# An encoder layer on eight cores: state matmuls, bias products, a weight scaling and slab stores at other places in the order

## The chip, the cores and the metric

The kernel runs on the eight cores of one Trainium2 chip, as one program with different data. It is written by hand: five programs, one for each engine (TensorE does the matmuls, VectorE, ScalarE and GpSimd the rest, SyncE issues most DMAs), tied together by semaphores. Each engine works through its list in order. The metric is the device time of the slowest core in microseconds. Every core computes alone; nothing is exchanged.

## What is computed

One layer of a streaming encoder: adaLN modulation from a small vector, one input projection, a matrix-memory group (mLSTM, four heads) and a banded attention group (eight heads), an output projection with a gate, and a feed-forward part. Cut to what matters here:

```python
sh1, sc1, ga1, sh2, sc2, ga2 = split(silu(c) @ w_ada + b_ada, 6)
h = rmsnorm(x, g_norm1) * (1 + sc1) + sh1
mq, mk, mv, mo, mi, mf, aq, ak, av = split(h @ w_in)
# per chunk of tokens: m_new is the running maximum, b the summed forget gates
c_new = exp(b_end + m - m_new) * c + einsum('s,sd,sv->dv', w_src, kc, vc)
h_m = rmsnorm(mlstm_out, g_mlstm_out) * sigmoid(mo)
x = x + ga1 * (concat(h_m, attn) @ w_out)
x = x + ga2 * (relu(h2 @ w_up) ** 2 @ w_down)      # h2 from rmsnorm(x, g_norm2), sc2, sh2
```

The prompt has four sequences of 8192 tokens. Two cores share one: each computes the output of 4096 tokens. Both run the first half once more without output, only for the state `c` with which the second half begins (on the core of the first half this pass has zeros as input and its result is multiplied by a flag). Each core also has one sample sequence of 32 tokens.

## The kernel before

**Start.** GpSimd's queue brings `w_ada` in twelve slabs of 512 columns through four buffers, and between these the parts of `w_in` and `w_out`, all cast to bf16 on the way. The modulation vectors come from small matmuls, `mod(j)`, one per slab; VectorE adds the bias in `mod_add(j)`, which also frees their PSUM bank.

**Prefix** (the pass for the state; `for t in range(NPT)`, eight tiles of 512 tokens, about 21 us each). In tile `t` TensorE makes four key blocks (`pkv(t, b, C_K, ...)`, 8 matmuls of 512 columns for 128 tokens) and four value blocks (`C_V`), with the gates' sums between them (`pgates_a`, `_b`, `_c`), the gate product and norm sums of the next tile (`pz`, `n1p`), and at the end the state matmuls, `pstate(t)`: 16 matmuls over the tile's keys and values. VectorE writes keys and values to SBUF (`pre_k`, `pre_v`: `Kp4`, `vx4`, one set, overwritten by each tile), and adds the state to `Chat` (`pre_chat`). ScalarE scales and squares x. The shift part of the modulation enters as a bias: `bias(...)` multiplies the shift vector by a part of `w_in`, 16 matmuls, once for keys, for values (`bvr`, 512 columns, in tile 2) and for the attention keys and values (`bar`, 256 columns, in tile 5). The last two are read only behind the prefix.

**PSUM.** All results go to eight banks in turn. `ring(key, rel, val)` takes the next one and waits until the semaphore that frees its last user has come; `ring2` takes two that are a pair. An operation that is put elsewhere so gives every later one another bank.

**Blocks** (`for k in range(NBLK + 6)`). Block 0 is the sample, blocks 1 to 32 are 128 tokens each. Blocks 1 to 3 (`early_step`) run with hardly any feed-forward work between them; from block 3 on TensorE works on feed-forward groups of an earlier tile in the gaps (`ffn(k, x)`), first for tile 0 (the sample and block 1) until block 5, then for the others. x of block `k + 2` comes through two buffers `xb`; ScalarE squares it early in block `k` (`sq1`), ahead of the casts of block `k`'s queries and keys.

**Feed-forward slabs.** `w_up` and `w_down` are 16 slabs of 1 MB in bf16. Every core keeps a bf16 copy of them in its own DRAM (`wup_s`, `wdn_s`), from which all later tiles load. Slabs 0 to 5 are cast into SBUF, used there for tile 0, and stored from there. Slabs 6 to 15 are cast from DRAM to DRAM by GpSimd's queue (`keep_slab`, 40 DMAs), issued behind the loads of slabs 4 and 5, and these wait for `p_pkv` and `p_stp`, that is for the last state matmuls and the attention-key product behind them. For tile 0, slabs 6 to 15 are then loaded by SyncE (`load_slab(0, i)`, L1806), each behind its cast (`st_w`, counted for two slabs together) and behind the use of its buffer.

**SyncE's list** in the blocks, for each `k`: load x of block `k + 3` (L1794; from block 3 on it waits until VectorE has read the buffer), in `k == 0` the six stores (L1835, each pair waits for its load), and the slab loads due.

**VectorE in block 0**: behind `mix` come `gammas(1, ...)` (the gains of the second norm), the copy of the sample's `n`, the scaling of the first four parts of `wout` by `g_mlstm_out`, and then the gates of block 1 (`gates_z(1)`).

Of the kernel before, what the change touches and what calls it, by code (L numbers as in the profile page):

```python
# [9 lines left out]
ALU = mybir.AluOpType  # L10
# [5 lines left out]
TS = 32  # L16
# [14 lines left out]
def build_program(NM, NP):  # L31
# [31 lines left out]
    with es:  # L63
# [168 lines left out]
        def tensor_program(e):  # L232
# [336 lines left out]
            for t in range(NPT):  # L569
                nxt = t + 1 < NPT  # L570
                mods = MODS.get(t, [])
                if t > 0:
                    for b in range(4):
                        pkv(t, b, C_K, "pk", "d_kp4", "p_kp4")
                        if b == 1:
                            pgates_a(t)
                        else:
                            for j in mods:
                                mod(j, (0, 0, 1, 3)[b], (1, 0, 3, 4)[b])
                        if b == 2:  # L580
                            pgates_b(t)
                if not nxt:
                    n1(ni(0), TS)
                for b in range(4):
                    pkv(t, b, C_V, "pv4", "d_vp", "p_vp")
                    if b == 0:
                        pgates_b(0) if t == 0 else pgates_c(t)
                    if t == 0 and b == 1:
                        pgates_c(0)
                    if nxt and b in (1, 2):  # L590
                        pz(t + 1, 2 * b - 2, 2 * b)
                    if nxt and b == 2:
                        n1p(t + 1, 0, 2)
                if t == 2:
                    bias(ring(("bv",), "d_bias", 5), lambda kc: win[:, kc, C_V:C_V + 512], 512)
                if t == 5:
                    e.wait_ge(S("ld_wr"), 16)
                    bias(ring(("ba",), "d_bias", 6), lambda kc: win[:, kc, C_AK:C_AK + 256], 256)
                if nxt:
                    n1p(t + 1, 2, 4)  # L600
                    pstate(t)

            n1(ni(1), 128)
# [3 lines left out]
            mu_rep()  # L607
            pstate(NPT - 1)
# [477 lines left out]
        def vector_program(e):  # L1086
# [68 lines left out]
            def pre_k(t, b):  # L1155
                e.wait_ge(S("p_kp4"), 4 * t + b + 1)
                if b == 0:
                    e.wait_ge(S("a_rsp"), 2 * t + 2)
                stt(Kp4[b], bank(place[("pk", t, b)]), rst[t % 2][:, b:b + 1], bkr, ALU.mult, ALU.add, "d_kp4")
# [319 lines left out]
            for t in range(NPT):  # L1479
# [22 lines left out]
                pre_m(t)  # L1502
                pre_k(t, 3)
# [4 lines left out]
                for j in MODS.get(t, []):  # L1508
                    mod_add(j)
# [14 lines left out]
                if t == 2:  # L1524
                    e.wait_ge(S("p_bias"), 3)
                    cp(bvr, bank(place[("bv",)]), "d_bias")
# [5 lines left out]
                if t == 5:  # L1532
                    e.wait_ge(S("p_bias"), 4)
                    cp(bar, bank(place[("ba",)])[:, 0:256], "d_bias")

            gates_z(0)
            cp(BM[0:4, :], mu[:, :], "d_bm")
            pre_chat(NPT - 1)
            gates_nf(0)
            e.wait_ge(S("p_pkv"), 1)  # L1540
# [59 lines left out]
            for k in range(NBLK + 6):  # L1600
# [55 lines left out]
                if k == 0:  # L1656
                    e.wait_ge(S("d_mod"), 10)
                    gammas(1, gn2T, 32)
                    e.wait_ge(S("d_chat"), 1)
                    cp(nvec[:], ChatS[:, :, 128], "d_nv")  # L1660
                    e.wait_ge(S("ld_wout"), 16)
                    for h in range(4):
                        ts(wout[:, h, :], wout[:, h, :], gmo[:, h:h + 1], ALU.mult, "d_wout" if h == 3 else None)
# [117 lines left out]
        def sync_program(e):  # L1781
# [47 lines left out]
            for k in range(NBLK + 6):  # L1829
                if k + 3 <= NBLK:  # L1830
                    load_xb(k + 3)
                if k == 0:
                    for i in range(6):
# [134 lines left out]
```

## Time and profile before

| | |
|---|---|
| device time, three runs | 1908.19, 1791.53, 1899.47 us (median 1899.47) |
| the profiled execution | 1789.31 us, spans of its cores 1775.2 to 1787.8 us |
| TensorE busy | 1670.9 us, 93% of the span |
| VectorE, ScalarE, GpSimd busy | 56%, 44%, 6% |
| chain that ended last | TensorE 80%, DMA 6%, issue 4%, ScalarE 4%, VectorE 4% |

The page cuts the span into 40 slices of 44.7 us. The first is the start, slices 2 to 5 hold the prefix, up to about 240 us; in slices 6 to 8 the blocks begin, and from the ninth or tenth on TensorE is at 9 tenths or more. A wait in a list is idle time of the engine named first, put down to what ended it; where many instructions stand on one line, as with helpers, the tile names tell them apart. Names ending in a number lose it: `sb_fs` is each of three buffers. A DMA's row on SyncE or GpSimd is its issue, and landing is counted from there.

### The profile page before, as it was taken

What the parts mean: (1) busy time and instruction counts of PE and PEld (TensorE: products, weight loads), DVE (VectorE), ACT (ScalarE), POOL (GpSimd) and SP (SyncE); (2) the same over time, 40 slices, a digit from 0 to 9 for tenths busy, and PEclk for the clock granted to TensorE, in tenths of its full rate; (3) what the DMA queues carried; (4) which work ended last, traced back from release to release, by engine and by line L of the source; (5) the groups of instructions that cost most, each with busy time, mean ns of one, the idle gap of its engine ahead of it and who ended that gap; (6) DMA issues with size and microseconds to landing.
All of it is one profiled execution on the core that took longest, in us unless ns stands there. A gap on an engine that the chain in (4) does not pass through costs nothing.

```text
span 1787.8 us, 39210 instructions; the slowest of 8 cores (1775.2 to 1787.8 us)
## 1 busy us (share of the span) xinstructions
PE 1670.9 (93%) x13786; PEld 1009.2 (56%) x13786; DVE 1004.8 (56%) x2842; ACT 786.2 (44%) x1520; POOL 99.7 (6%) x186
## 2 busy tenths in 40 slices
PE   3599977789999999999999999999999999999999
PEld 1355545577666655555555555555555555555444
DVE  2366655676666665566556655565566656644311
ACT  2366433564553454345534553455335533542220
POOL 2201041000000000000000000000000000000100
PEclk9699977899999999999999999999999999999999
DMA  9999889997324533352235223533353334223644
GB/s 186 215 205 203 190 148 206 121 200 221 122 107 143 189 107 110 130 174 98 98 130 176 105 106 131 177 107 107 130 177 107 107 131 165 96 95 118 184 161 136
DMA packets 54524, 260.12 MB, mean 146 GB/s; under 512 B 6208, under 2 KB 10464, under 8 KB 31936
## 3 DMA queue, kind: packets, MB, share of 16 engines
q1 hardware_dynamic: 28752, 190.48, 32.7%
q0 software_dynamic: 24864, 65.96, 19.1%
q8 instruction: 117, 1.92, 0.4%
q10 hardware_dynamic: 720, 1.18, 0.2%
q14 instruction: 71, 0.58, 0.1%
HBM read 271.47 MB, written 34.48 MB: 171 GB/s over the span
## 4 chain that ended last, share of the span: by engine, by line
PE 80%; DMA 6%; issue 4%; ACT 4%; DVE 4%; POOL 1%; DVEq 0%; ACTq 0%; another core or an unknown queue 0%; SPq 0%; POOLq 0%
PE psp L548 24%; PE psp L535 21%; PE psp L268 15%; PE psp L516 6%; PE psp L383 6%; DMA sb_h2T<-w_ada 3%; DMA sb_xb<-xmb 3%; ACT sb_PmA L720 2%; DMA sb_uT<-w_up 1%; ACT sb_uT L720 1%; PE psp L484 1%; PE psp L496 1%; PE psp L506 1%; PE psp L318 1%; DVE sb_PmA L1108 1%
## 5 line engine op out<-in xcount | busy, mean ns | idle before, releaser
L548 PE MATMUL psp<-sb_uT,sb_fs 128*128 128x512 bf16 (+2 forms) x2176 | 467.6, 364 | 0.0
L535 PE MATMUL psp<-sb_h2T,sb_fs 128*128 128x512 bf16 (+1 forms) x2048 | 459.2, 373 | 0.0
L548 PEld LDWEIGHTS psp<-sb_uT,sb_fs 128*128 128x128 bf16 x2176 | 201.8, 98 | 194.6 <-issue 2.9
L535 PEld LDWEIGHTS psp<-sb_h2T,sb_fs 128*128 128x128 bf16 x2048 | 192.3, 98 | 192.2 <-issue 3.2
L1098 DVE SCALAR_TENSOR_TENSOR sb_xr<-psp,sb_modT,sb_xr 128x128 f32<-128x128 f32 (+2 forms) x329 | 121.7, 419 | 261.8 <-PE psp L516 135.0
L720 ACT ACTIVATE sb_uT<-psp 128x512 bf16<-128x512 f32 (+3 forms) x292 | 161.6, 556 | 220.7 <-PE psp L535 220.2
L268 PE MATMUL psp<-sb_win,sb_hT 128*128 128x512 bf16 (+3 forms) x1056 | 231.8, 364 | 12.7 <-ACT sb_PmA L720 9.2
L1088 DVE TENSOR_TENSOR sb_uT<-sb_uT 128x512 bf16<-128x512 bf16 (+2 forms) x288 | 112.7, 395 | 181.0 <-ACT sb_uT L720 178.2
L268 PEld LDWEIGHTS psp<-sb_win,sb_hT 128*128 128x128 bf16 (+1 forms) x1056 | 103.0, 100 | 118.9 <-issue 28.9
L720 ACT ACTIVATE sb_sq<-sb_xr 128x1024 f32<-128x1024 f32 x46 | 94.9, 2064 | 125.9 <-DVE sb_rs L1108 81.8
L268 PE MATMUL psp<-sb_win,sb_uT 128*128 128x512 bf16 (+1 forms) x520 | 125.9, 389 | 11.9 <-DMA sb_win<-w_k 6.0
L383 PE MATMUL psp<-sb_hT,sb_win 128*128 128x128 bf16 (+1 forms) x2112 | 126.4, 218 | 1.3 <-DVE sb_GA L1088 1.0
L383 PEld LDWEIGHTS psp<-sb_hT,sb_win 128*128 128x128 bf16 x2112 | 119.8, 98 | 9.0 <-issue 2.8
L516 PEld LDWEIGHTS psp<-sb_PmA,sb_wout 128*128 128x128 bf16 x1856 | 108.4, 98 | 12.4
L516 PE MATMUL psp<-sb_PmA,sb_wout 128*128 128x128 bf16 x1856 | 113.1, 219 | 0.0
L720 ACT ACTIVATE sb_Eo<-psp 128x512 f32<-128x512 f32 (+1 forms) x66 | 39.4, 597 | 161.2 <-PE psp L268 161.2
L720 ACT ACTIVATE sb_PmA<-psp,sb_rks 128x512 bf16<-128x512 f32 (+1 forms) x130 | 87.1, 676 | 18.2 <-PE psp L484 18.0
L1765 POOL DMA_DIRECT2D ym<-sb_xr x56 | 30.4, 543 | 1156.5 <-DVE sb_xr L1098 1134.3
L268 PEld LDWEIGHTS psp<-sb_win,sb_uT 128*128 128x128 bf16 x520 | 49.2, 101 | 63.6 <-issue 17.8
L1108 DVE TENSOR_REDUCE sb_rs<-sb_sq 128x128 f32<-128x1024 f32 (+1 forms) x63 | 75.5, 1198 | 10.3 <-ACT sb_sq L720 10.2
L720 ACT ACTIVATE sb_sq<-sb_xb 128x1024 f32<-128x1024 f32 x32 | 66.1, 2066 | 7.3 <-DMA sb_xb<-xmb 7.3
L720 ACT ACTIVATE sb_kT<-psp 128x512 bf16<-128x512 f32 (+1 forms) x33 | 19.4, 586 | 107.1 <-PE psp L383 107.1
(241 smaller groups left out, 1856.4 us busy)
## 6 DMA issues: line engine op xcount, KB each, us to landing
sb_fs<-wdn_s SPq DMA_DIRECT2D x68, 1024.0 KB, 5.8
sb_fs<-wup_s SPq DMA_DIRECT2D x66, 1024.0 KB, 5.8
sb_xr<-xp SPq DMA_DIRECT2D x8, 2048.0 KB, 14.4
sb_xb<-xmb SPq DMA_DIRECT2D x32, 512.0 KB, 6.3
ym<-sb_xr POOLq DMA_DIRECT2D x56, 256.0 KB, 5.3
sb_xr<-xm POOLq DMA_DIRECT2D x12, 1024.0 KB, 7.5
sb_fs<-w_ada POOLq DMA_DIRECT2D x36, 256.0 KB, 24.2
wdn_s<-w_down POOLq DMA_DIRECT2D x32, 256.0 KB, 96.0
```

The lines of the kernel that those rows point to most:

```text
L268: i = e.matmul(pb[0:T, 0:ncols], lhsT=src[:, kc, :], rhs=win[:, kc, c0:c0 + ncols], start=(kc == 0), stop=(kc == KC - 1))
L318: i = e.matmul(pb[:, 0:ncols], lhsT=shb[:, part, kc:kc + 1].to_broadcast([128, 128]), rhs=w(kc), start=(part == 0 and kc == 0), stop=(part ...
L383: i = e.matmul(pb[:, h * 128:h * 128 + T], lhsT=win[:, kc, c0 + h * 128:c0 + (h + 1) * 128], rhs=hTk(k)[:, kc, :], start=(kc == 0), stop=( ...
L484: i = e.matmul(o, lhsT=kTs[ks][r0:r0 + 64, kv, 0:Tb], rhs=qTs[r0:r0 + 64, 2 * kv:2 * kv + 2, 0:T], start=True, stop=True)
L516: i = e.matmul(pb[:, cc * 128:cc * 128 + T], lhsT=wout[:, kc, c * 128:(c + 1) * 128], rhs=mix_of(k)[:, kc, 0:T], start=(kc == 0), stop=(kc ...
L535: m = e.matmul(pb[:, 0:N], lhsT=slab_of(f, i)[:, kc, (s % 4) * 128:(s % 4 + 1) * 128], rhs=h2_of(f)[:, kc, :], start=(kc == 0), stop=(kc = ...
L548: m = e.matmul(pb[:, 0:N], lhsT=w[:, j, :], rhs=u_of(f)[:, j, :], start=(j == 0), stop=(j == 31))
L720: i = e.activation(out=out, in_=in_, func=func, **kw)
L1088: i = e.tensor_tensor(out=out, in0=a, in1=b, op=op)
L1098: i = e.scalar_tensor_tensor(out=out, in0=a, scalar=s, in1=b, op0=op0, op1=op1)
L1108: e.tensor_reduce(out=out, in_=a, axis=AX.X, op=op).then_inc(S(sem), 1)
L1765: e.dma_start(out=ym_d[u, c], in_=xr[u % 2][:, c, :]).then_inc(S("st_ya" if c < 4 else "st_yb"), 16)
```

## The change

Five things are put elsewhere, and one wait is added.

- TensorE: `pstate(t - 1)` stands behind the first key block of tile `t`, no longer at the end of tile `t - 1`. VectorE's first key write of tile `t` then waits for it (`p_stp`).
- TensorE: a modulation piece is made in two halves, behind key blocks 0 and 2 (before: one quarter, two, one, behind blocks 0, 2 and 3). VectorE's `mod_add` stands ahead of its fourth key write instead of behind it and a reduction. The sample's norm sum `n1(0)` stands behind the first value block of tile 7.
- TensorE: the bias product for values follows the prefix, the one for attention keys and values `mu_rep`, in the other half of that bank. VectorE's copies follow.
- VectorE: the second gains and the scaling of `wout` are in tile 7 of the prefix.
- SyncE: three slab stores stand in `k == 1` and three in `k == 2`, each behind that block's x load.

```diff
@@ tensor_program
                         pkv(t, b, C_K, "pk", "d_kp4", "p_kp4")
+                        if b == 0:
+                            pstate(t - 1)
                         if b == 1:
                             pgates_a(t)
-                        else:
+                        if b in (0, 2):
                             for j in mods:
-                                mod(j, (0, 0, 1, 3)[b], (1, 0, 3, 4)[b])
+                                mod(j, b, b + 2)
                         if b == 2:
                             pgates_b(t)
-                if not nxt:
-                    n1(ni(0), TS)
...
+                    if not nxt and b == 0:
+                        n1(ni(0), TS)
...
-                if t == 2:
-                    bias(ring(("bv",), "d_bias", 5), lambda kc: win[:, kc, C_V:C_V + 512], 512)
-                if t == 5:
-                    e.wait_ge(S("ld_wr"), 16)
-                    bias(ring(("ba",), "d_bias", 6), lambda kc: win[:, kc, C_AK:C_AK + 256], 256)
                 if nxt:
                     n1p(t + 1, 2, 4)
-                    pstate(t)
-
+
+            bias(ring(("bv",), "d_bias", 5), lambda kc: win[:, kc, C_V:C_V + 512], 512)
             n1(ni(1), 128)
...
             mu_rep()
+            e.wait_ge(S("ld_wr"), 16)
+            bias(bank(place[("mur",)])[:, 256:512], lambda kc: win[:, kc, C_AK:C_AK + 256], 256)
             pstate(NPT - 1)
@@ vector_program, pre_k
                 if b == 0:
                     e.wait_ge(S("a_rsp"), 2 * t + 2)
+                    if t > 0:
+                        e.wait_ge(S("p_stp"), t)
@@ vector_program, prefix
                 pre_m(t)
+                for j in MODS.get(t, []):
+                    mod_add(j)
                 pre_k(t, 3)
...
-                for j in MODS.get(t, []):
-                    mod_add(j)
+                if not nxt:
+                    e.wait_ge(S("d_mod"), 10)
+                    gammas(1, gn2T, 32)
+                    e.wait_ge(S("ld_wout"), 16)
+                    for h in range(4):
+                        ts(wout[:, h, :], wout[:, h, :], gmo[:, h:h + 1], ALU.mult, "d_wout" if h == 3 else None)
                 pre_g(t)
...
             gates_z(0)
             cp(BM[0:4, :], mu[:, :], "d_bm")
+            e.wait_ge(S("p_bias"), 3)
+            cp(bvr, bank(place[("bv",)]), "d_bias")
             pre_chat(NPT - 1)
             gates_nf(0)
+            e.wait_ge(S("p_bias"), 4)
+            cp(bar, bank(place[("mur",)])[:, 256:512], "d_bias")
@@ vector_program, block 0
                 if k == 0:
-                    e.wait_ge(S("d_mod"), 10)
-                    gammas(1, gn2T, 32)
                     e.wait_ge(S("d_chat"), 1)
                     cp(nvec[:], ChatS[:, :, 128], "d_nv")
-                    e.wait_ge(S("ld_wout"), 16)
-                    for h in range(4):
-                        ts(wout[:, h, :], wout[:, h, :], gmo[:, h:h + 1], ALU.mult, "d_wout" if h == 3 else None)
@@ sync_program
-                if k == 0:
-                    for i in range(6):
+                if k in (1, 2):
+                    for i in range(3 * k - 3, 3 * k):
                         e.wait_ge(S("ld_sc%d" % (i // 2)), 32)
                         e.dma_start(out=wup_s[i], in_=slot_a[i]).then_inc(S("st_sc"), 16)
```

On TensorE, the end of tile 2 and the start of tile 3 (L268 with `sb_uT` is a key or value block, L318 a bias product, L348 the state matmuls, L311 norm sums, L279 a modulation piece):

```order
 L311 MATMUL psp<-sb_ones_f,sb_PmA 128x1 x2
 L268 MATMUL psp<-sb_win,sb_uT 128x512 x8
-L318 MATMUL psp<-sb_win,sb_shb 128x512 x16
 L311 MATMUL psp<-sb_ones_f,sb_PmA 128x1 x2
+L268 MATMUL psp<-sb_win,sb_uT 128x512 x8
 L348 MATMUL psp<-sb_uT 128x129 x16
-L268 MATMUL psp<-sb_win,sb_uT 128x512 x8
-L279 MATMUL psp<-sb_siluT,sb_fs 128x2 x8
+L279 MATMUL psp<-sb_siluT,sb_fs 128x2 x16
 L268 MATMUL psp<-sb_win,sb_uT 128x512 x8
 L354 MATMUL psp<-sb_lf,sb_cst 128x16
```

The bias product is gone from there, the state matmuls have a key block ahead of them, and two quarters of the modulation piece follow instead of one.

On TensorE, the last tile of the prefix and what follows it (L287 is the norm sum of the sample and of block 1, L371 the last gate matmul; L268 with `sb_hT` is the sample's product), and further down the place behind `mu_rep` (L426):

```order
 L287 MATMUL psp<-sb_rs,sb_ones_f 128x32
-L268 MATMUL psp<-sb_win,sb_uT 128x512 x8
-L371 MATMUL psp<-sb_GA,sb_ones_f 128x8
 L268 MATMUL psp<-sb_win,sb_uT 128x512 x24
+L318 MATMUL psp<-sb_win,sb_shb 128x512 x16
 L287 MATMUL psp<-sb_rs,sb_ones_f 128x128
 L268 MATMUL psp<-sb_win,sb_hT 32x264 x8
```

```order
 L412 MATMUL psp<-sb_lf,sb_ones_f 128x4
 L426 MATMUL psp<-sb_cst,sb_BM 128x128
+L318 MATMUL psp<-sb_win,sb_shb 128x256 x16
 L348 MATMUL psp<-sb_uT 128x129 x16
 L268 MATMUL psp<-sb_win,sb_uT 128x256 x8
```

The bias product of 512 columns stands between the last value block and block 1's norm sum, the one of 256 columns ahead of the last state matmuls.

On SyncE, from the x load of block 3 on, before (numbers of buffers kept; lines behind 1087 have moved by one in the changed kernel):

```order
L1794 DMA sb_xb1<-xmb 128x1024
L1835 DMA wup_s<-sb_fs0 128x4096
L1835 DMA wup_s<-sb_fs1 128x4096
L1835 DMA wup_s<-sb_h2T1 128x4096
L1835 DMA wup_s<-sb_fs2 128x4096
L1835 DMA wup_s<-sb_uT 128x4096 x2
L1794 DMA sb_xb0<-xmb 128x1024
L1794 DMA sb_xb1<-xmb 128x1024
L1794 DMA sb_xb0<-xmb 128x1024
```

And in the changed kernel:

```order
L1795 DMA sb_xb1<-xmb 128x1024
L1795 DMA sb_xb0<-xmb 128x1024
L1836 DMA wup_s<-sb_fs0 128x4096
L1836 DMA wup_s<-sb_fs1 128x4096
L1836 DMA wup_s<-sb_h2T1 128x4096
L1795 DMA sb_xb1<-xmb 128x1024
L1836 DMA wup_s<-sb_fs2 128x4096
L1836 DMA wup_s<-sb_uT 128x4096 x2
L1795 DMA sb_xb0<-xmb 128x1024
```

The x load of block 4 stands ahead of all stores, that of block 5 behind three, that of block 6 behind six.

## Rows read from the trace of the kernel before

**Rows 1.** The page of the profile: its span, and TensorE's busy tenths in 40 slices
```profile
span 1787.8 us, 39210 instructions; the slowest of 8 cores (1775.2 to 1787.8 us)
...
PE   3599977789999999999999999999999999999999
```

**Rows 2.** Waits of TensorE from 60 to 230 us: releaser, us, times, longest
```profile
PE psp L348 <- DVE sb_uT L1088: 5.0, 5, 1.0
PE psp L268 <- DVE sb_modT L1088: 3.3, 5, 0.8
...
PE psp L287 <- DVE sb_rs L1108: 1.1, 1, 1.1
PE psp L268 <- DVE sb_gz L1088: 1.0, 2, 0.6
```

**Rows 3.** Timeline of TensorE in the prefix: start us, us, instruction, idle before
```profile
126.29 3.62 PE L318 MATMUL psp<-sb_win,sb_shb 128*128 128x512 bf16 x16
...
151.81 1.07 PE L348 MATMUL psp<-sb_uT 128*128 128x129 bf16 x16 [0.99 <-DVE sb_uT L1088]
...
192.55 1.91 PE L318 MATMUL psp<-sb_win,sb_shb 128*128 128x256 bf16 x16
...
238.62 0.46 PE L287 MATMUL psp<-sb_rs,sb_ones_f 128*128 128x128 f32 x2 [1.92 <-DVE sb_rs L1108]
...
242.19 1.94 PE L348 MATMUL psp<-sb_uT 128*128 128x129 bf16 x16
```

**Rows 4.** Timeline of VectorE and of TensorE in block 0
```profile
270.66 1.66 DVE L1093 TENSOR_SCALAR sb_wout<-sb_wout,sb_cst 128x1024 bf16<-128x1024 bf16 x4
...
273.29 0.56 PE L411 MATMUL psp<-sb_lf,sb_cst 128*128 128x4 f32 x2 [3.40 <-ACT sb_lf L720]
```

**Rows 5.** Chain that ended last, pieces in order of time: start us, us
```profile
246.96 20.52 DMA sb_uT<-w_up
268.78 45.43 DMA sb_xb<-xmb
```

**Rows 6.** Landing of the x load (block 5) issued between 290 and 300 us
```profile
DMA to landing us min/median/max: 23.7/23.7/23.7
```

**Rows 7.** Timeline of ScalarE and of TensorE in blocks 2 and 3
```profile
314.35 2.04 ACT L720 ACTIVATE sb_sq<-sb_xb 128x1024 f32<-128x1024 f32 x1 [7.31 <-DMA sb_xb<-xmb]
...
318.03 0.59 PE L434 MATMUL psp<-sb_qT,sb_kT 128*128 128x128 bf16 x4 [6.61 <-ACT sb_kT L720]
...
340.13 2.10 ACT L720 ACTIVATE sb_sq<-sb_xb 128x1024 f32<-128x1024 f32 x1
```

**Rows 8.** Three stretches: busy us by engine, then PEclk, DMA share, GB/s
```profile
90.00:200.00 110.00, 102.87 (x894) 60.68 (x893) 72.94 (x166) 70.04 (x89) 9.02 (x17) 1.00 1.03 211
200.00:250.00 50.00, 41.76 (x373) 25.72 (x371) 30.61 (x89) 16.25 (x31) 5.69 (x11) 0.90 0.72 145
250.00:420.00 170.00, 136.45 (x1559) 103.53 (x1560) 110.81 (x362) 85.46 (x204) 22.99 (x43) 0.86 1.00 181
```

**Rows 9.** Timeline of GpSimd, SyncE and TensorE: casts, second last slab
```profile
247.48 0.55 POOL L1707 DMA_DIRECT2D wup_s<-w_up  x1
...
422.21 0.32 SPq L1806 DMA_DIRECT2D sb_h2T<-wdn_s  x1
...
435.47 0.72 PE L548 MATMUL psp<-sb_uT,sb_h2T 128*128 128x160 bf16 x8
```

**Rows 10.** Landing of that slab load of 422.21
```profile
DMA to landing us min/median/max: 6.5/6.5/6.5
```

**Rows 11.** Core 0, timeline of SyncE and of TensorE: the same slab
```profile
416.32 0.32 SPq L1806 DMA_DIRECT2D sb_h2T<-wdn_s  x1
...
422.90 0.72 PE L548 MATMUL psp<-sb_uT,sb_h2T 128*128 128x160 bf16 x8
```

**Rows 12.** Waits of VectorE from 88 to 230 us
```profile
DVE sb_uT L1098 <- PE psp L268: 27.8, 14, 2.8
```

**Rows 13.** DMA issues from 140 to 150 us: count, KB, us to landing
```profile
sb_wout<-w_out POOLq DMA_DIRECT2D x1, 2048.0 KB, 47.5
```

More of the change, by code:

```diff
@@ L1524, in vector_program @@
                 if t == 2:
-                    e.wait_ge(S("p_bias"), 3)
-                    cp(bvr, bank(place[("bv",)]), "d_bias")
                     e.wait_ge(S("ld_ck"), 32)
@@ L1531, in vector_program @@
                     cp(ChatS[:, :, 128], nvec[:], "d_n0")
-                if t == 5:
-                    e.wait_ge(S("p_bias"), 4)
-                    cp(bar, bank(place[("ba",)])[:, 0:256], "d_bias")
             gates_z(0)
             cp(BM[0:4, :], mu[:, :], "d_bm")
+            e.wait_ge(S("p_bias"), 3)
+            cp(bvr, bank(place[("bv",)]), "d_bias")
             pre_chat(NPT - 1)
             gates_nf(0)
+            e.wait_ge(S("p_bias"), 4)
+            cp(bar, bank(place[("mur",)])[:, 256:512], "d_bias")
             e.wait_ge(S("p_pkv"), 1)
```

## The prediction

> **What bounds the kernel now.** I read the page first. One execution spans 1787.8 us on the slowest core, core 3 [rows 1]. The device time of that execution is 1789.3 us, so 1.5 us lie around the span. The three unprofiled runs read 1908.2, 1791.5 and 1899.5: the fastest stands 0.1% above the profiled one, the median 1899.5 six per cent. My sum is made against the profiled execution, and is a forecast for executions of its kind. In the slices of the page TensorE stands at 9 from the ninth slice on (a slice is 44.7 us) [rows 1]: it works almost without a gap from about 400 us to the end, so whatever lets TensorE get there earlier should arrive at the end one for one. All the parts of this change lie ahead of that.
>
> Next the list of TensorE's waits in the prefix [rows 2]. The reader is to see four short waits that repeat: 5.0 us in 5 for the state matmuls (each waits for the last value block from VectorE), 3.3 in 5 for a modulation bank, 1.0 in 2 for the gates, 1.1 in 1 for the sample's norm sum. Together 10.4 us. The timeline of TensorE [rows 3] shows one of the first kind (0.99 us idle, then 1.07 us of work), the two bias products (3.62 and 1.91 us), a wait of 1.92 us for the first block's norm sum after the last tile, and the last state matmuls at 1.94 us for the same 16 matmuls that took 1.07 before: TensorE is at the lower of its two clocks (1.2 of 2.4 GHz) there.
>
> Then the start of the blocks. VectorE scales the output weights for 1.66 us while the gates of block 1 stand behind it, and TensorE waits 3.40 us for these [rows 4]. The chain that ended last runs through two transfers there: a slab, requested at 246.96 and 20.52 us under way, and behind it the x load of block 4, issued at 268.78 and landing 45.43 us later [rows 5]. SyncE has the six slab stores between its x loads, and the last two of these had to wait for that slab. The next x load takes 23.7 [rows 6]. ScalarE stands 7.31 us for the first, and TensorE 6.61 [rows 7].
>
> Last the transfers. The 16 DMA engines are full from 90 to 200 us, 0.72 busy over the next 50, and full again from 250 to 420 [rows 8]. The stretch behind that is set by the slab casts on GpSimd's queue: the first is issued at 247.48, and SyncE's load of the second last slab waits for the last of them until 422.21. It lands in 6.5 us and TensorE first reads it at 435.47 [rows 9, 10]. This leaves 6.8 us between landing and use. Core 0, which is 12.6 us earlier at this point, issues it at 416.32 and reads it at 422.90: with the same 6.5 us it has 0.1 left [rows 11].
>
> **Part 1, the prefix.** The state matmuls of a tile now stand behind the next tile's first key block. That block gives them 1.8 us of cover (half of the 3.62 that 16 matmuls of its size take) where 1.0 was missing, so 5.0 us go. I walked through the eight PSUM banks in the new order. The value block that waited for the modulation bank now waits for a bank of the state matmuls, free long before; the modulation bank goes to the gate product two blocks on. The gate waits had their bank in the first key block, which now takes one that is free too. So 3.3 and 1.0 go as well, and so does the 1.1 of the sample's sum, which stands one value block later. Gain 10.4. The new wait of VectorE (its first key block must not overwrite what the state matmuls still read) delays it by about 1 us per tile; it waits 27.8 us for key blocks in 14 cases as it is [rows 12], so this is cover it can give. Behind that wait stand the addition to the state, the next key block and the gates' sums; TensorE asks for the last of these only behind the first value block, four blocks on. In tile 6, which has two modulation pieces, the first value block takes the bank of one of them and VectorE frees it behind a reduction and the maxima; from the order of operations I put 0.8 us on it, and 0.3 on tile 7. These two are estimates. They are bounded by nothing and by three waits of the kind now seen (3.3 in 5, so 0.7 each). Prefix: 10.4 - 1.1 = 9.3.
>
> **Part 2, the bias products.** 3.6 + 1.9 us leave the prefix. The large one now stands where TensorE idled for 1.92 us, so it costs 3.6 - 1.9 = 1.7. The small one costs 1.9 in full ahead of the last state matmuls. Net 5.5 - 3.6 = 1.9 gained. Here the clock enters. If TensorE is at its low clock, the small product costs 3.8 rather than 1.9 (the ratio 1.94 to 1.07 of the state matmuls says 1.8 times). If the filled gap keeps the clock up, the state matmuls save 0.9 and the product behind them as much. So part 2 lies between 0 and 3.7; I take 1.9.
>
> **Part 3, output weights.** 1.66 us plus 0.2 for the gains leave block 0, so the gates of block 1 come 1.8 us earlier and 3.40 becomes 1.6. In tile 7 these operations hold back the last steps of VectorE by 1.9 us. What is late then is the norm sum of the first block, and this has the 3.6 us bias product as cover. Without that cover it would cost 1.9. The weights' load, issued between 140 and 150, takes 47.5 us [rows 13], so it is there before 198 and the new use lies at 215 at the earliest (the end of the prefix near 238, less 11, less the 12 us of blocks behind it); the modulation count they wait for is reached in tile 6.
>
> **Part 4, stores behind x loads.** The load of block 4 no longer waits for the last two slabs and has no store ahead on its queue. It is issued when VectorE has taken block 2's x, so no later than 268.78 - 11.2 = 257.6. ScalarE was ready for it at 314.35 - 7.31 = 307.0, and will be at 307.0 - 13.0 = 294.0, so it may take 36 us. The nearest row for a load whose stores are mostly done is 23.7, the farthest 45.4 with six stores ahead; with none ahead I take the near one. So 6.6 us go, all of it (the far one would leave a wait of 9 us and gain nothing). The load of block 5 now has three stores ahead. It was issued after 290 [rows 6], before 300, and first read at 340.13 [rows 7], at least 40 us later. The 6.6 gained come off that: 33 us, which hold the 23.7 but not the 45.4. Stores and loads are the same as before, so the transfers add up to the same.
>
> TensorE's side: 9.3 + 1.9 + 1.8 + 6.6 = 19.6 us.
>
> **The other side.** The casts start when the last state matmuls and the key product behind them are done, so earlier by parts 1 and 2 only, 9.3 + 1.9 = 11.2 us. From there the DMA engines are full and have the same bytes to move up to the last slabs. So the last slab comes 11.2 us earlier, and TensorE can use no more than the 6.8 of margin on top: 18.0 us on core 3. On core 0 it is 11.2 + 0.1. The limit is the smaller of 19.6 and 18.0. Forecast: 1787.8 - 18.0 = 1769.8 of span, and with 1.5 around it **1771 us**. Core 0 gains only 11.3 and was 12.6 earlier, so core 3 stays the slowest.
>
> The Trainium skill, in "DMA: Bandwidth & Descriptors", section "Issuing engines are not separate DMA queues", says that transfers issued from SyncE, ScalarE and GpSimd all run on the same 16 engines and interleave, whoever issued them. This speaks against counting part 4 in full: by the rule a store that is moved takes the same time from the casts later. The trace agrees in that the engines are at 1.00 of their time from 250 to 420 [rows 8]. By the rule the sum is 18.0, without it 19.6.
>
> **Rivals.** (a) The casts don't bind, because fewer loads compete with them early on or the clock stays up in block 0 and 1. Then TensorE's side counts alone: 19.6 to some 27 (3.7 rather than 1.9 in part 2, and up to 5 us where half clock on core 3 now makes rows twice as long, at a granted clock of 0.86 between 250 and 420 [rows 8]). That is 1762 to 1770. Core 0's margin of 0.1 speaks against it. (b) The transfers bind the prefix as well. The engines have 0.28 x 50 = 14 us of idle time between 200 and 250, and an advance of 11.2 uses most of it. If the x loads and modulation weights, which fill the engines up to 200, can use only half, 4 to 5 us are lost and more waits come in tile 6 or 7: 1775 to 1785. That the engines were on time for every tile behind the first, with waits for VectorE alone [rows 2], speaks against it; their share of 1.03 from 90 to 200 speaks for it [rows 8]. (c) The change does not do what it says in the prefix: VectorE's new wait passes on to the gates, and TensorE stands about 1 us per tile at the gate matmuls in place of the state matmuls. Seven tiles times 0.7 to 1 is 5 to 7: 1776 to 1778. VectorE's 27.8 us of waits speak against it. (d) Slower than before: three stores ahead of the x load of block 5 and three ahead of block 6, while the casts now run beside them. The load lands later than its use, and every later load on SyncE's queue, the slabs among them, is behind it. The price is landing less margin, and it decides from the point where a load takes more than the 33 us it has plus the 18 gained, 51 us. The longest on this queue is 45.4. It would give 1790 to 1800.
>
> **How the numbers follow.** Forecast, up to 5 us to either side for size errors: 0.50. (a) 0.17. (b) and (c) 0.27 together. (d) 0.05, and 0.01 for anything else. The range reaches from the near end of (a), less about the 0.1% by which two runs of the kernel before differ, 1761, to the far end of (b), 1785. It leaves out about 2 in 10, mostly sizes that I see too small. Two per cent, about what a measurement of this kernel can tell from no change, is 36 us: faster by that would need twice the sum, 0.03; slower 0.02; within it 0.95.
>
> **What would show it.** In the profile after: no wait at the state matmuls and at most 1.5 us for banks in the prefix; the first cast issued at 236 (234 to 238); the x load of block 4 issued ahead of any slab store and landing before 280; no wait of ScalarE for it; the output weights scaled before 220, and the gate wait at block 1 near 1.6; SyncE's load of the second last slab at 411, and TensorE reading it within a few us of its landing, with a wait of up to 2 for it. The forecast is wrong if the prefix shows waits for transfers, if the casts start later than 240, or if TensorE reads that slab with several us to spare: then the casts were no limit, and the time should be lower than mine.

## The result, and the profile after

| | before | after |
|---|---|---|
| device time, median of 11 runs each, same chip | 1792.69 us | 1788.41 us |
| ratio of the undisturbed runs | | 0.9972, 95% interval 0.9959 to 0.9985 |
| the profiled execution | 1789.31 us | 1788.58 us |
| slowest core | core 3, 1787.8 us | core 0, 1787.0 us |

Some executions of either kernel run in a slower state of a whole die (the 1899 and 1908 among the three first runs of before); all ratios, and all medians of the experiments, leave those out, and for the same reason the profile of one kernel in experiment 2 is read on cores 4 to 7 alone. The change makes the kernel about 5 us faster, 0.3%, where 1771 was forecast, 18 us. The first thing to see is that the gain differs by core. The spans of all cores after, in us, against the 1775 to 1788 of before:

```profile
core 0: 1787.0 us, clock 0.974
core 1: 1777.7 us, clock 0.977
core 2: 1782.3 us, clock 0.976
core 3: 1765.8 us, clock 0.981
core 4: 1783.0 us, clock 0.977
core 5: 1774.7 us, clock 0.978
core 6: 1777.9 us, clock 0.976
core 7: 1778.4 us, clock 0.976
```

Core 3, from which the forecast was worked out, came down by 22.0 us. Core 0, which ended at 1775.3 before, is 11.7 us longer. The time is that of the slowest core. The list of TensorE's waits from 60 to 230 us, the answer to [rows 2], for core 0 (releaser, us, times, longest):

```profile
PE psp L279 <- DMA sb_fs<-w_ada: 9.1, 1, 9.1
PE psp L279 <- DMA sb_h2T<-w_ada: 7.8, 1, 7.8
PE psp L354 <- DVE sb_uT L1097: 3.3, 1, 3.3
...
PE psp L268 <- DVE sb_modT L1087: 0.3, 1, 0.3
```

and for core 3:

```profile
PE psp L354 <- DVE sb_uT L1097: 3.3, 1, 3.3
PE psp L279 <- DMA sb_h2T<-w_ada: 2.3, 1, 2.3
...
PE psp L268 <- DVE sb_modT L1087: 1.1, 2, 0.8
```

The waits at the state matmuls and for the gates are gone, that for the modulation bank has shrunk from 3.3 to 0.3 or 1.1. In their place stands a wait that the kernel before did not have on any core: `mod(10)` and `mod(11)` wait for the last two slabs of the modulation weights. It is 16.9 us on core 0, 2.3 on core 3 and 5.6 to 16.8 on the others. TensorE's timeline on core 0, answering to [rows 3]:

```profile
201.53 1.07 PE L348 MATMUL psp<-sb_uT 128*128 128x129 bf16 x16
211.69 0.57 PE L279 MATMUL psp<-sb_siluT,sb_fs 128*128 128x2 bf16 x16 [9.09 <-DMA sb_fs<-w_ada]
220.05 0.57 PE L279 MATMUL psp<-sb_siluT,sb_h2T 128*128 128x2 bf16 x16 [7.79 <-DMA sb_h2T<-w_ada]
```

The state matmuls of tile 6 stand at 201.5, at 213.8 before on this core, though they are one key block later in the program now. What the change gained up to there it hands to the two waits. The four DMAs of the last slab are issued from 180.8 to 182.4 us before and from 168.2 to 169.7 after on core 0. The view of that tile gives the times from issue to landing, before, for the last two of the four (the first two took 6.0 and 7.1):

```profile
DMA to landing us min/median/max: 8.3/12.5/16.8
```

and after, for all four:

```profile
DMA to landing us min/median/max: 31.4/38.7/50.1
```

So the slab is asked for 12.7 us earlier and is complete at 169.7 + 50.1 = 219.8, 20.6 us later than before, where it was complete at 182.4 + 16.8 = 199.2. On core 3 the four are issued from 183.8 to 185.4 before:

```profile
DMA to landing us min/median/max: 10.6/17.4/22.2
```

The last lands at 185.4 + 22.2 = 207.6, and at 205.2 after. TensorE's first use of the slab before, on core 3 and on core 0:

```profile
219.61 0.34 PE L279 MATMUL psp<-sb_siluT,sb_h2T 128*128 128x2 bf16 x8
...
216.64 0.34 PE L279 MATMUL psp<-sb_siluT,sb_h2T 128*128 128x2 bf16 x8
```

The windows of core 0, in the columns of [rows 8]:

```profile
90.00:200.00 110.00, 107.95 (x978) 64.50 (x993) 81.45 (x186) 75.92 (x91) 10.65 (x20) 1.00 1.04 211
200.00:250.00 50.00, 31.32 (x235) 18.56 (x237) 17.22 (x52) 4.79 (x13) 0.53 (x1) 0.76 0.69 137
250.00:420.00 170.00, 136.02 (x1601) 103.29 (x1609) 115.62 (x377) 88.22 (x216) 25.32 (x49) 0.89 1.01 174
```

and in steps of 10 us:

```profile
210.00:220.00 10.00, 0.57 (x16) 0.51 (x16) 0.00 (x0) 0.00 (x0) 0.00 (x0) 0.50 1.03 175
220.00:230.00 10.00, 9.71 (x80) 5.74 (x82) 1.72 (x4) 0.00 (x0) 0.00 (x0) 0.55 0.74 137
...
240.00:250.00 10.00, 8.79 (x71) 6.19 (x70) 4.62 (x13) 0.88 (x4) 0.00 (x0) 1.00 0.00 0
```

The DMA engines are full from 90 to 220; before, they were at 0.49 of their time between 200 and 210 on this core. An earlier TensorE did not bring the data earlier there; it made more of the requests that come next start while the slab was still on its way. These are x of the main tiles at 175.5 and 196.0 us (185.8 and 208.6 before) and, on the slab's own queue, the first feed-forward slabs at 187.7 and 198.7 (204.0 and 211.3 before). Before, only the one at 185.8 stood ahead of the landing at 199.2. Experiment 2 moves one of the x loads; no run moves the feed-forward slabs, so their share is not shown. Two costs follow from the wait. TensorE has stood, and its granted clock is 0.50 of full speed between 210 and 220 and 0.55 between 220 and 230. From the state matmuls of tile 6 to the last transposes of the prefix core 0 needs 38.5 us without the waits, core 3, counted the same way, 34.2: 4.3 us more. And the slab casts, which wait for the end of the prefix, start at 252.0 on core 0 (244.8 before); the engines idle from 240 to 250 and are full again behind it.

The remaining places answer to [rows 4] and [rows 9]:

```profile
276.82 0.56 PE L411 MATMUL psp<-sb_lf,sb_cst 128*128 128x4 f32 x2 [1.66 <-ACT sb_lf L719]
```

```profile
233.36 4.12 POOL L1708 DMA_DIRECT2D wup_s<-w_up  x8
...
402.35 0.32 SPq L1807 DMA_DIRECT2D sb_h2T<-wdn_s  x1
...
416.27 0.72 PE L548 MATMUL psp<-sb_uT,sb_h2T 128*128 128x160 bf16 x8
```

The first is core 0's gate wait in block 0, 1.66 instead of 3.40. The others are core 3's casts, its load of the second last slab, and TensorE's first use of it, 14.1, 19.9 and 19.2 us earlier than before. On core 3 that load lands in 8.0 us (6.5 before [rows 10]) and leaves 5.9 to spare. Core 7, whose casts start 9.4 us later than core 3's (242.81), waits for the slab (cores 0, 1 and 2 do so for 2.8 to 3.9 us):

```profile
426.81 1.23 PE L548 MATMUL psp<-sb_uT,sb_h2T 128*128 128x160 bf16 x8 [7.76 <-DMA sb_h2T<-wdn_s]
```

### The profile page after: what moved, and what is told of

Its sections match the earlier page's. It is cut to its first block, busy times and chain, and to the rows that moved or that the text cites. A ratio compares the mean times of both kernels' runs of the same rounds, so it can differ in the third digit from the quotient of the medians.

```text
span 1787.0 us, 39021 instructions; the slowest of 8 cores (1765.8 to 1787.0 us)
## 1 busy us (share of the span) xinstructions
PE 1654.0 (93%) x13591; PEld 1007.3 (56%) x13786; DVE 1005.4 (56%) x2842; ACT 785.6 (44%) x1520; POOL 98.5 (6%) x186
## 3 DMA queue, kind: packets, MB, share of 16 engines
q0 software_dynamic: 24864, 65.96, 19.2%
## 4 chain that ended last, share of the span: by engine, by line
PE 82%; issue 5%; ACT 4%; another core or an unknown queue 3%; DMA 3%; DVE 3%; POOL 0%; DVEq 0%; ACTq 0%; SPq 0%; POOLq 0%
PE psp L548 23%; PE psp L535 20%; PE psp L268 17%; PE psp L383 6%; PE psp L516 6%; DMA sb_h2T<-w_ada 3%; ACT sb_PmA L719 2%; PE psp L496 1%; ACT sb_uT L719 1%; PE psp L484 1%; PE psp L506 1%; PE psp L318 1%; ACT sb_Eo L719 1%; PE psp L411 0%
## 5 line engine op out<-in xcount | busy, mean ns | idle before, releaser
L548 PE MATMUL psp<-sb_uT,sb_fs 128*128 128x512 bf16 (+2 forms) x2113 | 457.0, 364 | 4.5 <-issue 1.7
L535 PE MATMUL psp<-sb_h2T,sb_fs 128*128 128x512 bf16 (+1 forms) x1982 | 447.8, 372 | 4.8 <-issue 1.9
L268 PE MATMUL psp<-sb_win,sb_hT 128*128 128x512 bf16 (+3 forms) x1014 | 224.5, 360 | 15.5 <-ACT sb_PmA L719 8.7
L268 PEld LDWEIGHTS psp<-sb_win,sb_hT 128*128 128x128 bf16 (+1 forms) x1056 | 102.6, 99 | 118.8 <-issue 29.0
L268 PE MATMUL psp<-sb_win,sb_uT 128*128 128x512 bf16 (+1 forms) x498 | 122.3, 392 | 10.0 <-DMA sb_win<-w_k 6.6
L268 PEld LDWEIGHTS psp<-sb_win,sb_uT 128*128 128x128 bf16 x520 | 49.9, 103 | 61.7 <-issue 16.4
```

The source lines that it names most:

```text
L268: i = e.matmul(pb[0:T, 0:ncols], lhsT=src[:, kc, :], rhs=win[:, kc, c0:c0 + ncols], start=(kc == 0), stop=(kc == KC - 1))
L535: m = e.matmul(pb[:, 0:N], lhsT=slab_of(f, i)[:, kc, (s % 4) * 128:(s % 4 + 1) * 128], rhs=h2_of(f)[:, kc, :], start=(kc == 0), stop=(kc = ...
L548: m = e.matmul(pb[:, 0:N], lhsT=w[:, j, :], rhs=u_of(f)[:, j, :], start=(j == 0), stop=(j == 31))
```

## The experiments

**Theory B**: the DMA engines are full in the prefix; the last modulation slabs land when they land, TensorE now comes before them, and the slowest core is the one where they are latest. Rivals: another bound of the same size right behind (N), the slabs' own queue and not the load beside them (Q), total bytes and not their order (V).

**1. The two products moved out of the way.** The kernel after, with

```diff
-        MODS = {2: [4], 3: [5], 4: [6], 5: [7], 6: [8, 9], 7: [10, 11]}
+        MODS = {2: [4], 3: [5], 4: [6], 5: [7], 6: [8, 9]}
...
             mu_rep()
+            mod(10)
+            mod(11)
             e.wait_ge(S("ld_wr"), 16)
```

(their results in a free part of `mu_rep`'s bank, their additions behind the key product's).

> The kernel after, with the last two modulation products taken out of tile 7 of the prefix and put ahead of the last bias product, some 17 us later; the same work. Theory B (the DMA engines are full in the prefix, so the last two weight slabs land when they land, 211 and 220 us on core 0, and TensorE, which now comes 12 us earlier, stands for them): the two waits of 9.1 and 7.8 us go, the prefix of core 0 ends some 15 us earlier, and the slowest core comes down to what core 3 shows, 1766 to 1772 us. Rival N (the waits only stood in front of a second bound, the slab casts or the transfers of the main loop): the prefix ends earlier but a wait of the same size comes at the slab loads, time within 4 us of 1788.

Measured 1771.52 us, ratio to before 0.9889 (0.9872 to 0.9907). Neither slab is waited for, the prefix of core 0 ends 17.6 us earlier (last transposes at 239.3 instead of 256.9), and the spans are 1757.9 to 1770.0. N falls. The two products take 0.95 and 0.99 us where they now stand. Moving them was worth 14.9 us by the ratios, and 13.3 lay between the forecast (1771 of 1789.3 us, 0.9898) and the measurement.

**2. One x load out of the way, alone and with 1.** `xm` of the second main tile, 2 MB, issued at 196 us, moved to block 1:

```diff
-            for t in range(min(2, NMT)):
+            def load_xm(t):
...
+            load_xm(0)
...
                 if k + 3 <= NBLK:
                     load_xb(k + 3)
+                if k == 1:
+                    load_xm(1)
```

> The kernel after, with the 2 MB load of the main loop's second tile of x (issued at 196 us, while slabs 10 and 11 of the modulation weights were under way) moved behind the x load of block 4. Theory B: 2 MB less in front of the last slab, about 10 us of all engines at 210 GB/s; the wait for slab 11 shrinks by 5 to 8 us, that for slab 10 hardly, time 1780 to 1784. Rival Q (the slabs are late for their own queue, GpSimd's, in which they stand behind w_out, and not for the load beside them): the waits stay at 9 and 8 us and the time at 1788.

> Both of these edits. Theory B: as with the products moved alone, 1766 to 1772, since the moved products no longer wait for anything; the load adds nothing more. Rival N: at or above 1784.

Alone: 1781.4 to 1784.0 us in the three runs that the ratio rests on, 0.9949 (0.9931 to 0.9967), inside what B expected. In its profile cores 4 to 7 wait 6.4, 0, 1.9 and 1.6 us for the two slabs, where the kernel after has 16.8, 7.6, 5.6 and 10.7. The wait for slab 10, which I expected to stay, is gone there too (10.0 us in the kernel after, on core 4). So the load beside them counts, and Q does not hold alone. With edit 1: 1779.11, 0.9925 (0.9903 to 0.9946), 7 us **slower** than edit 1 alone, where I expected no difference. The prefix is as short as in 1, but now the 2 MB stand in the blocks, between the casts, and every core waits 5.6 to 9.4 us for the second last slab of tile 0 (with edit 1 alone six of them do, 0.9 to 4.4), and another 2.0 to 9.3 us for slabs just ahead of it. Core 7:

```profile
424.17 1.23 PE L549 MATMUL psp<-sb_uT,sb_h2T 128*128 128x160 bf16 x8 [9.37 <-DMA sb_h2T<-wdn_s]
```

That is the cap of the prediction, the slab side, at work: with the prefix cured, 2 MB more behind it cost 7 us. The Trainium skill, "DMA: Bandwidth & Descriptors", section "Issuing engines are not separate DMA queues", says that transfers of SyncE and GpSimd share the same engines and interleave. This pair agrees: a load on SyncE's queue holds up slabs on GpSimd's in the prefix, and casts on it in the blocks.

**3. Same bytes, other order.** The load of the output weights behind the last two slabs, with part 3 undone (the scaling back in block 0), and part 3 undone alone to compare:

```diff
-            e.dma_start(out=wout[:], in_=wout_d).then_inc(S("ld_wout"), 16)
             load_wa(10)
             load_wa(11)
+            e.dma_start(out=wout[:], in_=wout_d).then_inc(S("ld_wout"), 16)
```

> The kernel after, with the scaling of the output weights put back into block 0 and their 2 MB load put behind the last two slabs of the modulation weights (it stood ahead of them). Same bytes, other order. Theory B (order in a full set of DMA engines): the slabs land some 10 us earlier, at or before TensorE's arrival, the waits in tile 7 go or fall under 2 us, and the time is 1771 to 1775, that is what moving the products gave, and 1.8 us for the scaling. Rival V (total bytes of the prefix bind, the order is nothing): the wait goes to block 0, where the scaling stands for the output weights, or to the slab loads, and the time is 1785 or more.

> The kernel after, with the scaling of the output weights put back into block 0 and the load left where it is; what the run before it is to be compared with. The prediction priced the scaling's move at 1.8 us: 1789 to 1791. By theory B, with the waits of tile 7 unchanged at 6 to 17 us on most cores, the same.

Load last: 1770.92, 0.9903 (0.9877 to 0.9929); one of the eight executions behind the ratio took 1789.97 us, the others 1769.5 to 1774.8. No core waits for modulation weights. The last slab's DMAs on core 4, issued from 171.0 to 172.6:

```profile
DMA to landing us min/median/max: 8.8/15.3/24.4
```

It is complete at 197.0, 8.4 us ahead of its use at 205.4. V falls: what counts is what stands in front, and the output weights are not needed before block 1. The Trainium skill, "DMA: Bandwidth & Descriptors", section "Two DMAs through the same engine are not ordered", says that descriptors of one queue start in order on a DMA engine, though an earlier one need not have finished writing when a later one completes; the landing on core 4 of 24.4 us with the output weights behind and 49.7 with them in front (the kernel after) agrees with the first half.

Part 3 undone alone gave 1782.22, 0.9952 (0.9937 to 0.9967), 6 us below the kernel after by the medians and 3.6 by the ratios. I expected 1789 to 1791, so this was a miss, taken up in 6.

**4. The parts one by one, on the kernel before.** State matmuls alone (with the modulation pieces and the norm sum that go with them); bias products alone; scaling alone; stores alone. Their edits are those of the diff.

> The kernel before, with part 1 alone: the state product of a tile behind the next tile's first key block, and the modulation products and their additions in the places that go with it. The prediction counted 9.3 us for this step. Theory B: before, slab 11 landed by 206 us and was needed at 219.6, 14 us of slack; the step takes 9.3 us of it and should still keep most of its gain, with waits for the weights of 0 to 5 us on some cores; the slowest core 1783 to 1788. If the step itself gave nothing (the waits for the state only changed their name), 1792.

> The kernel before, with part 2 alone: both bias products behind the prefix. The prediction: they leave 3.6 and 1.9 us of tiles 2 and 5 and come back as 3.6 and 1.9 us behind the prefix, 1.9 us lost of it by its step, so 1790 to 1794; theory B says that the tiles before tile 7 then end up to 4 us earlier, inside the 14 us of slack that slab 11 has before, so no new wait for the weights of over 2 us.

> The kernel before, with part 3 alone: gains and scaling of the output weights in tile 7. The prediction: 1.8 us less in block 0, nothing more in tile 7, 1789 to 1790. The two runs before (with and without this part, on the kernel after: 1788 and 1782) speak for a loss: if the scaling itself costs 1.6 us or more in front of the first transposes and the gain in block 0 only balances it, 1791 to 1793; if it costs what that pair shows, 1796.

> The kernel before, with part 4 alone: the six slab stores in blocks 1 and 2, behind the x loads of blocks 4 and 5. The prediction: the wait of 6.6 us in block 1 goes on the cores that have it, 1786. If the slab casts bind at their old place in time (the slab loads of blocks 3 to 5), it gives 0 to 2 us, 1790 to 1792.

| part alone | median, us | ratio (95% interval) | forecast of its step, us |
|---|---|---|---|
| 1 state | 1785.24 | 0.9971 (0.9956 to 0.9986) | 9.3 |
| 2 bias | 1787.88 | 0.9985 (0.9972 to 0.9997) | 1.9 |
| 3 scaling | 1791.03 | 1.0003 (0.9993 to 1.0013) | 1.8 |
| 4 stores | 1783.51 | 0.9948 (0.9908 to 0.9987) | 6.6 |

Part 1 gives 5.2 us by its ratio. In its profile six cores wait for no slab and reach the last transposes at 235.6 to 239.3 us (before 246.0 to 251.8), some 11 us earlier; cores 0 and 7 wait 9.5 and 7.0 us and are the late ones. So the first part by itself already meets the late slabs. (The slack of 14 us in two of the texts above is 12.0 when the last of the four landings is read.) Part 2 gives 2.7 us, a little more than the 1790 to 1794 of its text, and no wait for slabs. Part 3 takes 1.7 us off block 0 (gate wait 1.7 to 2.1 us), and the time does not move: the x load of block 4, still behind the stores, takes it. Core 1, block 2, 6.97 us before:

```profile
317.85 0.59 PE L434 MATMUL psp<-sb_qT,sb_kT 128*128 128x128 bf16 x4 [10.24 <-ACT sb_kT L720]
```

Part 4 gives 7.6 us by the medians (9.3 by its ratio, 2.3 to 16.5 by the interval), and no core waits for the x load in block 2 any more (1.8 to 8.4 us on six cores before). Four cores now wait for the second last slab instead, 0.8 to 5.1 us.

**5. Two controls.** The two products moved as in 1, on the kernel before; and the kernel after with the stores back in block 0.

```diff
             for k in range(NBLK + 6):
                 if k + 3 <= NBLK:
                     load_xb(k + 3)
-                if k in (1, 2):
-                    for i in range(3 * k - 3, 3 * k):
+                if k == 0:
+                    for i in range(6):
```

> The kernel before, with the last two modulation products moved to the end of the prefix as in the first run. A control: before, TensorE reaches them at 216 to 220 us, when both slabs have landed, and waits for neither. Theory B (the products cost something only where TensorE comes before the slabs): 1790 to 1793, no gain. If the move gains by itself, by clearing tile 7 for the gates or by earlier buffers, 1775 to 1782, and then the first run says nothing of late slabs.

> The kernel after, with the six slab stores put back into block 0, ahead of the x load of block 4. By the prediction the x load then lands some 6 us late in block 1 and that comes on top of the prefix: 1793 to 1796. By the rival in which the slab side binds (casts and slab loads), it costs nothing: 1786 to 1790.

The first: 1793.45, 1.0022 (0.9992 to 1.0052). The move that gives 15 us on the kernel after gives nothing on the one before. It is worth something only where TensorE comes before the slabs. The second: 1791.13, 0.9995 (0.9984 to 1.0007), between the two forecasts of its text, so parts 1 to 3 together give nothing that can be measured, and what the kernel after gained comes with part 4, as far as two occasions can be compared (see 6). Its wait in block 2, core 0:

```profile
318.24 0.59 PE L434 MATMUL psp<-sb_qT,sb_kT 128*128 128x128 bf16 x4 [11.12 <-ACT sb_kT L719]
```

**6. Does the scaling cost 6 us in tile 7?** The pair of 3 said so, part 3 alone said 0. Once more both kernels, side by side on one chip, and a third with the scaling at the end of tile 7:

```diff
-                if not nxt:
-                    e.wait_ge(S("d_mod"), 10)
-                    gammas(1, gn2T, 32)
-                    e.wait_ge(S("ld_wout"), 16)
-                    for h in range(4):
-                        ts(wout[:, h, :], wout[:, h, :], gmo[:, h:h + 1], ALU.mult, "d_wout" if h == 3 else None)
                 pre_g(t)
...
                 pre_v(t, 3)
+                if not nxt:
+                    e.wait_ge(S("d_mod"), 10)
+                    gammas(1, gn2T, 32)
+                    e.wait_ge(S("ld_wout"), 16)
+                    for h in range(4):
+                        ts(wout[:, h, :], wout[:, h, :], gmo[:, h:h + 1], ALU.mult, "d_wout" if h == 3 else None)
```

> The kernel after, unchanged, beside the next one. If the scaling costs 6 us in its place: 1786 to 1789. If the 6 us were of occasion: within 2 us of the next one.

> The kernel after with the scaling back in block 0, unchanged from its earlier run. If the scaling costs 6 us in tile 7: 1781 to 1783, and 4 to 6 us below the one before it. If the 6 us were of occasion: within 2 us of it, and both anywhere in 1781 to 1789.

> The kernel after, with gains and scaling of the output weights at the end of tile 7 instead of ahead of its gates. If the scaling costs what it does because VectorE does it in front of the gates and the V products' evictions, behind late slabs: 1782 to 1784, as without it. If the place is nothing: as the kernel after in the same call, within 2 us.

In the order of the three texts above: ratios 0.9976 (0.9963 to 0.9988), 0.9974 (0.9965 to 0.9984) and 0.9971 (0.9960 to 0.9981), medians 1790.41, 1791.07 and 1790.93 beside 1796.42 for the kernel before on that chip. The place of the scaling is nothing that these runs can tell, and the 6 us were of occasion. One kernel so gave 0.9952 on one occasion and 0.9974 on another: a difference of 0.2% between runs of different occasions, such as that between parts 1 and 2, is no larger than this, while the 0.7 to 0.9% of experiments 1, 3 and 7 against the kernel after is. What differs is on how many cores both slabs come late: one in the earlier profile (core 1, 6.6 + 8.6 us, span 1779.3), three in the repeat (15.2 to 16.5 us in sum on cores 0, 4 and 7, spans 1786.1 to 1789.3), with the same kernel. Why a given core is the late one stays open.

**7. The best of it.** The load last as in 3, and the scaling in block 0 behind the gates of block 1, in a gap of VectorE:

```diff
                 if k < NBLK:
                     gates_nf(k + 1)
+                if k == 0:
+                    e.wait_ge(S("ld_wout"), 16)
+                    for h in range(4):
+                        ts(wout[:, h, :], wout[:, h, :], gmo[:, h:h + 1], ALU.mult, "d_wout" if h == 3 else None)
```

> The kernel after, with the output weights' load last, as in the run that gave 1771, and their scaling in block 0 behind the gates of block 1, where VectorE stood idle for 3.0 us on core 4. The scaling, 1.66 us, then lies in an idle time instead of in front of the gates; the wait of TensorE for the gates' sums in block 0 goes from 3.4 to about 1.7 us: 1768 to 1770, the fastest of all. If the scaling was never on the path, 1771.

Measured 1769.64, 0.9884 (0.9866 to 0.9903): 1.2% faster than before, 0.9% than the kernel after. The gate wait in block 0 is 1.85 us on core 0, and the spans of the eight cores lie close together (1762.4 to 1768.5). Six cores wait 0.3 to 9.0 us for the second last slab of tile 0: the slab side is what they meet next.

## Why the prediction was wrong

- **Part 1, waits in the prefix**: right in kind, and 2.1 us small. The state matmuls of tile 6 were to come at 216.8 + 1.8 (their new place) - 5.5 (the bias products) - 9.3 = 203.8 on core 3, and come at 201.7. All four waits of [rows 2] went or shrank as said, and VectorE's new wait shows nowhere on TensorE, so (c) falls.
- **Part 2**: 1.9 forecast, 2.7 by its own run (0.5 to 5.0 by the interval).
- **Part 3**: the gate wait fell from 3.40 to 1.66 as forecast (1.6). By itself it moved no time; the x load took it.
- **Part 4**: 6.6 forecast, 7.6 by the medians of its own run, so the moved stores did not take it back from the casts there. The x load of block 4 is issued at 239.3 on core 3, well ahead of 257.6, and ScalarE does not wait for it; the loads of blocks 5 and 6 are never waited for, so (d) falls.
- **The other side**: on core 3 the casts start 14.1 us earlier (11.2 forecast) and the slab's load 19.9 earlier, since the transfers between took 5.7 us less. So the cap lay further away than 18.0: core 3 gained 22.0. That it exists is shown by core 7's 7.8 us and by the second kernel of experiment 2.
- **The step that failed** is the wait for the modulation slabs, for which the sum had no term, and with it the step that let core 3 stand for all: "Core 0 gains only 11.3 and was 12.6 earlier, so core 3 stays the slowest". The term was put at nothing under (b), by the argument "that the engines were on time for every tile behind the first ... speaks against it". That no wait for a slab shows says that its margin is above zero, not how large it is. On core 3 it could be read: complete at 207.6, used at 219.6, so 12.0 us, against an advance of TensorE at that point of 9.3 + 5.5 = 14.8 by my own terms, with the engines at 1.03 of their time until 200. I set the 14 us of idle engines between 200 and 250 against it, but they come behind the slab's landing. Its own sign of being wrong, waits for transfers in the prefix, is what the profile showed.
- **What the runs showed in its place**: rival (b) was right in kind and too small, with 4 to 5 us lost and 1775 to 1785. Core 0 measured 16.9 us of waits and 4.3 us more for the same work at low clock. The margin alone does not explain core 0. There the slab was complete at 199.2 and first used at 216.6, a margin of 17.4 us, more than on core 3 and more than the advance of 14.8; core 4 had the smallest, 217.5 - 210.8 = 6.7. Core 0 waited all the same, as long as core 4 (16.9 and 16.8 us), because its slabs did not land at their old times: the last came 20.6 us later, the one ahead of it 24.3 (complete at 187.1 before, 211.4 after). The run in which the two products are moved gives 0.9889 where 0.9898 was forecast, so in total, if not term by term, the rest of the sum holds.

## What to carry to other kernels

Before an advance is counted, look at every load that the advanced engine needs on the way and subtract its landing from its first use, on every core. Where the DMA engines are full and the advance is near these margins, expect waits. The margins of before do not say where or how long: core 0 had the largest here and waited as long as the core with the smallest, since requests that come earlier by the same advance can make the load itself land later. The cure is cheap: put the first use of the late data, or a large load that stands in front of it, some microseconds further back. Where eight cores share the end, forecast the slowest core of the changed kernel, not the gain of the slowest one before.

## What the runs showed of the hardware

- The last of the same four 256 KB DMAs landed 16.8 us behind its issue before and 50.1 after on core 0. In both kernels a 2 MB load stands ahead on their queue; in the changed one 2 MB more of x and three feed-forward slabs are requested before they have landed. With the 2 MB load put behind them (experiment 3) it was 23.1 on that core and 24.4 on core 4.
- The wait costs more than its length. Granted clock 0.50 and 0.55 in the 20 us around its end on core 0, against 1.00 at the same times in the best kernel, whose matmuls did not stop; 4.3 us more for the same work.
- Which cores get their slabs late changes between executions of one kernel: the kernel after with part 3 undone gave 1782.2 and 1791.1 on two occasions, where the kernel before gave 1791.1 and 1796.4.
